# Twelve attention tasks per layer become eight: the context chunk's task of a head is joined to that of its second latent chunk

**Trace summary.** How to read it: one execution, slowest core, us unless ns; L and a number is a source line. 1 busy time by engine, 2 the same in 40 slices (tenths; PEclk the granted TensorE clock), 3 DMA queues, 4 the chain that set the end, 5 groups by cost and what they waited for, 6 DMA issues and landing times.

```text
span 1298.2 us, 20192 instructions
## 1 busy us (share of the span) xinstructions
PE 1279.7 (99%) x7608; PEld 1233.7 (95%) x7608; DVE 1082.1 (83%) x2016; ACT 653.5 (50%) x1106; POOL 183.7 (14%) x187
## 2 busy tenths in 40 slices
PE   7999999999999999999999999999999999999997
PEld 5999889999999999999999988999999999999997
DVE  6899878778987999999968998887888899999533
ACT  5643556555566454543374335655455654554332
POOL 0077000002210000001103910000042000000110
PEclk9999999999999999999999999999999999999999
DMA  9566436444443444458735662564435244444431
GB/s 361 196 231 211 147 121 218 166 158 134 147 146 117 144 162 151 158 187 278 234 114 181 210 211 84 179 220 144 141 130 195 82 166 143 163 134 165 151 126 58
DMA packets 60481, 216.26 MB, mean 167 GB/s; under 512 B 7104, under 2 KB 9408, under 8 KB 58848
## 3 DMA queue, kind: packets, MB, share of 16 engines
q1 hardware_dynamic: 56224, 199.38, 44.6%
q0 software_dynamic: 4016, 15.39, 3.8%
q10 hardware_dynamic: 144, 0.20, 0.0%
HBM read 211.17 MB, written 3.77 MB: 166 GB/s over the span
## 4 chain that ended last, share of the span: by engine, by line
PE 81%; DVE 11%; ACT 5%; issue 2%; DMA 1%; SPq 0%; DVEq 0%; ACTq 0%
PE acc L1003 24%; PE acc L1005 24%; PE acc L1004 24%; DVE cv L1947 2%; DVE wl L1766 2%; PE mix L1172 1%; PE mix L1200 1%; ACT hh L1385 1%; DVE junk_late L1855 1%; ACT th L1396 1%; PE mix L1266 1%; DMA x<-in_xp_dram 1%; PE mix L1186 1%; DVE ee L2085 1%; DVE hl L1771 1%
## 5 line engine op out<-in xcount | busy, mean ns | idle before, releaser
L1003 PE MATMUL acc<-hh,wh 128*128 128x384 f32 x1519 | 515.9, 340 | 1.3 <-DVE hl L1771 0.6
L1005 PE MATMUL acc<-hh,wl 128*128 128x384 f32 x1519 | 507.9, 334 | 0.0
L1004 PE MATMUL acc<-hl,wh 128*128 128x384 f32 x1519 | 507.7, 334 | 0.0
L1766 DVE TENSOR_TENSOR wl<-raw,wh 128x1024 fp32r<-128x1024 f32 (+1 forms) x276 | 341.9, 1240 | 70.0 <-ACT wh L1360 68.9
L1360 ACT ACTIVATE wh<-raw 128x1024 fp32r<-128x1024 f32 (+1 forms) x276 | 286.8, 1040 | 129.4 <-PE acc L1005 126.7
L1003 PEld LDWEIGHTS acc<-hh,wh 128*128 128x128 f32 x1519 | 285.3, 188 | 8.4 <-issue 3.1
L1004 PEld LDWEIGHTS acc<-hl,wh 128*128 128x128 f32 x1519 | 285.3, 188 | 1.5
L1005 PEld LDWEIGHTS acc<-hh,wl 128*128 128x128 f32 x1519 | 285.2, 188 | 0.0
L1947 DVE SCALAR_TENSOR_TENSOR cv<-acc,prm,cv 128x1 f32<-128x1 f32 (+1 forms) x416 | 153.7, 411 | 9.0 <-ACT cv L1523 1.9
L1005 PE MATMUL acc<-ah,wl 128*128 128x384 f32 x352 | 117.6, 334 | 0.0
L1003 PE MATMUL acc<-ah,wh 128*128 128x384 f32 x352 | 117.6, 334 | 0.0
(11 more groups left out here) (315 smaller groups left out, 1691.5 us busy)
## 6 DMA issues: line engine op xcount, KB each, us to landing
raw<-in_wstream_dram SPq DMA_DIRECT2D x248, 512.0 KB, 3.5
rawm<-in_wstream_dram SPq DMA_DIRECT2D x80, 512.0 KB, 4.2
raw<-in_wstream_dram SPq DMA_DIRECT2D x32, 448.0 KB, 3.5
head<-in_whead_dram SPq DMA_DIRECT2D x8, 1024.0 KB, 15.1
rowf<-runs_dram POOLq DMA_DIRECT2D x12, 256.0 KB, 4.3
rowb<-runs_dram POOLq DMA_DIRECT2D x12, 256.0 KB, 4.8
crow_late<-in_cvec_rows_dram POOLq DMA_DIRECT2D x2, 1024.0 KB, 6.5
crow<-in_cvec_rows_dram POOLq DMA_DIRECT2D x2, 1024.0 KB, 5.3
```

Of the source, the lines that this page charges most:

```text
L1003: mm(out, sh, mhi, start=start, stop=False)
L1004: mm(out, sh, mlo, start=False, stop=False)
L1005: return mm(out, sl, mhi, start=False, stop=stop)
L1766: tt(wl[:, s, 0:n], raw[:, raw_slot(u), 0:n], wh[:, s, 0:n].bitcast(F32), ALU.subtract).then_inc(lo_done, 1)
```

**Old kernel.**

| What | Value |
|---|---|
| time, median of three runs (lowest to highest) | 1299.09 us (1298.81 to 1299.22) |
| the profiled execution's own time | 1300.03 us |
| its span in the profile | 1298.2 us |
| TensorE busy (PE) | 1279.7 us, 99% |
| VectorE busy (DVE) | 1082.1 us, 83% |
| ScalarE busy (ACT) | 653.5 us, 50% |
| between 150 and 170 us: PE, DVE, ACT busy of 20 us | 20.00, 18.29, 12.93 us |
| the same between 190 and 210 us | 20.00, 16.36, 12.77 us |

**Task.**

```python
scale = ATT_QK_DIM ** -0.5                                   # ATT_QK_DIM = 64
s = jnp.einsum('bqhmd,bkhmd->bhmqk', qi, k) * scale          # m: the two maps
p = jax.nn.softmax(s, axis=-1)
a = p[:, :, 0] - lam * p[:, :, 1]
o = jnp.einsum('bhqk,bkhd->bqhd', a, v)                      # then RMSNorm per head
```

**Modification.** Tasks become (head, chunks): chunk 0 alone, then chunks 1 and 2 together, so that there are eight per layer, in slots 0 to 7. The context chunk's scores go to the last quarter of the two score banks and its weights to `sqa` and a new tile; it has four maxima, exponentials and sums beside those of chunk 1, and one transpose and copy with it. The values of the context chunk of a head are computed with those of the next head's chunk 0, in a bank of their own. The maxima of both maps are taken by one instruction. The rotations move to slots 0 to 5. What follows attention keeps its slots (`SLOT_X` is 14).

```diff
-NATT = HEADS * NCH
+TASKS = tuple((h, chunks) for h in range(HEADS) for chunks in ((0,), (1, 2)))
+NATT = len(TASKS)
+VALUES = tuple(([(i, TASKS[i][1][0])] if i < NATT else []) + ([(i - 1, 2)] if i and i % 2 == 0 else [])
+               for i in range(NATT + 1))
-ROTATE_SLOTS = (0, 1, 2, 3, 5, 6)
+ROTATE_SLOTS = (0, 1, 2, 3, 4, 5)
...
+        def score_banks(t):
+            if t < 2:
+                return mix5[:, 0:PAST + LAT], mix6[:, 0:PAST + LAT]
+            return mix5[:, LAST], mix6[:, LAST]
+        def value_bank(t):
+            return (mix5, mix7, mix6)[t][:, LAST]
...
             def scores(l, i):
-                if t == 0:
+                if i % 2 == 0:
                     pe.wait_ge(qk_done, count(l, 2 * HEADS, 2 * h + 1))
                 if i:
-                    pe.wait_ge(exp_done, count(l, NATT, i - 1))
+                    pe.wait_ge(exp_done, count(l, HEADS * NCH, last_part(i - 1)))
+                for t in chunks:
+                    nk, k0 = (PAST + LAT, 0) if t < 2 else (SEQ, PAST + CTX0)
+                    for m_, out in enumerate(score_banks(t)):
+                        q = slice(QK * m_, QK * m_ + QK)
+                        last = mm(out, qt[q, h, CHUNK0[t]:CHUNK0[t] + P], kt_[q, h, k0:k0 + nk], start=True, stop=True)
                 last.then_inc(s_done, 1)
...
             def transposes(l, i):
-                for b in range(n):
+                for b in range(3):
                     last = nc.tensor.transpose(mix7[:, P * b:P * b + P], pr[:, i % 2, 0, P * b:P * b + P], ident)
+                if i % 2:
+                    last = nc.tensor.transpose(mix7[:, LAST], weight_tiles(i, 2)[0], ident)
...
             def softmax_max(l, i):
-                nc.vector.reduce_max(mxb[:, i % 2, 0:1], mix5[:, 0:nk], AX.X)
-                step.then(nc.vector.reduce_max(mxb[:, i % 2, 1:2], mix6[:, 0:nk], AX.X))
+                for n, t in enumerate(TASKS[i][1]):
+                    both = mixes[:, 0:2, 0:PAST + LAT] if t < 2 else mixes[:, 0:2, LAST]
+                    last = nc.vector.reduce_max(mxb[:, i % 2, 2 * n:2 * n + 2], both, AX.X)
+                step.then(last)
...
             def softmax_mix(l, i):
+                for j, t in enumerate(chunks):
+                    dve.wait_ge(exp_done, count(l, HEADS * NCH, NCH * h + t))
+                    step.then(nc.vector.reciprocal(rcp[:, 2 * j:2 * j + 2], rsm[:, i % 2, 2 * j:2 * j + 2]))
+                    step.then(tt(rcp[:, 4 + j:5 + j], rcp[:, 2 * j + 1:2 * j + 2], nlam[:, :], ALU.mult))
+                    p0, p1 = weight_tiles(i, t)
+                    step.then(ts(p1, p1, rcp[:, 4 + j:5 + j], None, ALU.mult))
+                    last = stt(out=p0, in0=p0, scalar=rcp[:, 2 * j:2 * j + 1], in1=p1, op0=ALU.mult, op1=ALU.add)
+                last.then_inc(a_done, 1)
```

More of the change, by code:

```diff
@@ L221, with last_part @@
 TAB_FIRST = TAB["le"][0]
-NATT = HEADS * NCH
+TASKS = tuple((h, chunks) for h in range(HEADS) for chunks in ((0,), (1, 2)))
+NATT = len(TASKS)
+VALUES = tuple(([(i, TASKS[i][1][0])] if i < NATT else []) + ([(i - 1, 2)] if i and i % 2 == 0 else [])
+               for i in range(NATT + 1))
+NVAL = len(VALUES)
+def last_part(i):
+    return NCH * TASKS[i][0] + TASKS[i][1][-1]
 NY = NCH * SSD_G
@@ L369, in build @@
             pr = sb("pr", [P, 2, 2, PAST + LAT], where=a)
-            at_ = sb("at", [P, 2, PAST + LAT], where=a)
+            at_ = sb("at", [P, 2 * (PAST + LAT) + P], where=a)
+            prc = sb("prc", [P, P], where=a)
         with ExitStack() as a:
@@ L421, in build @@
         eal = sb("eal", [P, 16])
[L422 to L426, removed]
+        mxb = sb("mxb", [P, 2, 4])
+        nmb = sb("nmb", [P, 2, 4])
+        rsm = sb("rsm", [P, 2, 4])
+        oss = sb("oss", [P, HEADS * NCH])
+        rcp = sb("rcp", [P, 6])
         dtv = sb("dtv", [P, 48])
@@ L444, in build @@
         misc = ctx.enter_context(nc.psum_tensor("misc", [P, 512], F32))
-        mix5 = ctx.enter_context(nc.psum_tensor("mix5", [P, 512], F32))
-        mix6 = ctx.enter_context(nc.psum_tensor("mix6", [P, 512], F32))
-        mix7 = ctx.enter_context(nc.psum_tensor("mix7", [P, 512], F32))
+        mixes = ctx.enter_context(nc.psum_tensor("mixes", [P, 3, 512], F32))
+        mix5 = mixes[:, 0, :]
+        mix6 = mixes[:, 1, :]
+        mix7 = mixes[:, 2, :]
         dtc = gates[:, 13, :]
@@ L453, in build, with weight_tiles, turned @@
         mz = misc[:, 0:T]
+        LAST = slice(3 * P, 4 * P)
+        def score_banks(t):
+            if t < 2:
+                return mix5[:, 0:PAST + LAT], mix6[:, 0:PAST + LAT]
+            return mix5[:, LAST], mix6[:, LAST]
+        def weight_tiles(i, t):
+            if t < 2:
+                return pr[:, i % 2, 0, :], pr[:, i % 2, 1, :]
+            return sqa[:, 0:P], prc[:, :]
+        def turned(i):
+            a0 = (PAST + LAT) * (i % 2)
+            return at_[:, a0:a0 + P * (3 if i % 2 == 0 else 4)]
+        def value_bank(t):
+            return (mix5, mix7, mix6)[t][:, LAST]
         SUM_BANKS = (misc, mix5)
@@ L803, in _ @@
                         load_rows(l, ROW_SLOTS.index(u - MIX0))
-                    if u == MIX0 + NATT + 2:
-                        pool.wait_ge(av_done, count(l, NATT, NATT - 1))
+                    if u == MIX0 + SLOT_X:
+                        pool.wait_ge(av_done, count(l, NVAL, NVAL - 1))
                         pool.wait_ge(k_out, 16 * (l + 1))
@@ L1158, in scores @@
             def scores(l, i):
-                h, t = divmod(i, NCH)
-                nk, k0 = (PAST + LAT, 0) if t < 2 else (SEQ, PAST + CTX0)
-                if t == 0:
+                h, chunks = TASKS[i]
+                if i % 2 == 0:
                     pe.wait_ge(qk_done, count(l, 2 * HEADS, 2 * h + 1))
@@ L1167, in scores @@
                 if i:
-                    pe.wait_ge(exp_done, count(l, NATT, i - 1))
[L1170 to L1173, removed]
+                    pe.wait_ge(exp_done, count(l, HEADS * NCH, last_part(i - 1)))
[4 more added lines that the diff above has]
+                        last = mm(out, qt[q, h, CHUNK0[t]:CHUNK0[t] + P], kt_[q, h, k0:k0 + nk], start=True, stop=True)
                 last.then_inc(s_done, 1)
             def transposes(l, i):
-                n = 3 if i % NCH < 2 else 1
                 pe.wait_ge(a_done, count(l, NATT, i))
@@ L1184, in transposes @@
                     pe.wait_ge(scale_ready, KT // 2)
-                for b in range(n):
+                for b in range(3):
                     last = nc.tensor.transpose(mix7[:, P * b:P * b + P], pr[:, i % 2, 0, P * b:P * b + P], ident)
+                if i % 2:
+                    last = nc.tensor.transpose(mix7[:, LAST], weight_tiles(i, 2)[0], ident)
                 last.then_inc(tr_done, 1)
             def values(l, i):
-                h, t = divmod(i, NCH)
                 if i == 0:
                     pe.wait_ge(v_in, count(l, NCH, NCH - 1))
-                pe.wait_ge(at_done, count(l, NATT, i))
-                pe.wait_ge(exp_done, count(l, NATT, min(i + 1, NATT - 1)))
+                pe.wait_ge(at_done, count(l, NATT, min(i, NATT - 1)))
+                pe.wait_ge(exp_done, count(l, HEADS * NCH, last_part(min(i + 1, NATT - 1))))
                 if i:
[L1197 to L1201, removed]
+                    pe.wait_ge(o_done, count(l, NVAL, i - 1))
+                for n, t in VALUES[i]:
+                    h = TASKS[n][0]
+                    tiles = (0, 1, 2) if t < 2 else (3,)
+                    for b, v in enumerate(tiles):
+                        last = mm(value_bank(t), turned(n)[:, P * v:P * v + P], vv[:, v, P * h:P * h + P],
+                                  start=(b == 0), stop=(b == len(tiles) - 1))
                 last.then_inc(av_done, 1)
@@ L1210, in chunk @@
                 else:
-                    pe.wait_ge(o_done, count(l, NATT, NATT - 1))
+                    pe.wait_ge(o_done, count(l, NVAL, NVAL - 1))
                 for j in range(4):
@@ L1269, in mixers @@
             def mixers(l, s):
-                if 2 <= s < NATT + 2:
+                if 2 <= s < NVAL + 2:
                     values(l, s - 2)
@@ L1288, in mixers @@
                     if s == SLOT_X:
-                        pe.wait_ge(exp_done, count(l, NATT, NATT - 1))
+                        pe.wait_ge(exp_done, count(l, HEADS * NCH, last_part(NATT - 1)))
                     chunk(l, s - SLOT_X)
@@ L1563, in probabilities @@
             def probabilities(l, i):
-                nk = PAST + LAT if i % NCH < 2 else SEQ
                 act.wait_ge(nm_done, count(l, NATT, i))
@@ L1569, in probabilities @@
                     act.wait_ge(a_done, count(l, NATT, i - 2))
[L1570 to L1573, removed]
+                n = 0
+                for t in TASKS[i][1]:
+                    for out, bank in zip(weight_tiles(i, t), score_banks(t)):
+                        last = af(out, bank, ACT.Exp, bias=nmb[:, i % 2, n:n + 1], scale=SCALE,
```

(34 more changed lines are left out.)

**Estimate beforehand.** The prediction took TensorE, busy without a gap in the mixer stage, as the bound. Next to nothing gained and 3.5 us of waits per layer, 7 us for two layers, gave 1306.0 us, between 1300.0 and 1311.0.

**Outcome.** Change in run time: +0.39%.

The changed kernel takes 1303.93 us (median of six runs, 1303.58 to 1305.61), the kernel before 1299.09 us beside it: 1.0039 times as long, with a 95% interval of 1.0029 to 1.0049, or 4.84 us more.

What follows compares the result with a forecast made beforehand.

Steps and rivals of the forecast that it cites:

- TensorE would wait there: After slots 1, 3 and 5, TensorE waits for rotated keys: 1.6, about 1.4 and 1.0 us, some 4 us per layer.
- The sum for the first wait: Slot 1: later scores, maxima and context weights make keys ready at about 156.0 us; TensorE, there at 154.4, waits 1.6 us.
- its 3.5 us: Mixer stage: net loss per layer, some 4 us of waits less a little for the joined maxima; 7 us for two layers.
- The rotations' new places: Slots 0 to 5, kernel before: a rival claimed packing rotations there costs by itself, 1301 us or more; no chance given.
- The rival: Slots 0 to 5: VectorE's total work costs the time; shuffles ahead or behind both give about 1309 us; no chance given.
- The way in which the forecast could have come out on the other side: VectorE delays other work with two units of slack, waits vanish, shorter transposes and fewer switches leave 1298.3 us; faster 0.09.
- what TensorE saves: Attention: perhaps 0.1 us of TensorE per head; no product is taken away, so next to nothing gained.

**Why the prediction was right, and which term it mis-sized.**

**Main cause: six waits of TensorE for rotated keys.** With two slots per head instead of three, the scores of heads 1, 2 and 3 come right after the slot (the mixers' work between two units of the weight stream) in which VectorE rotates their keys, and that slot has become the heavier one. The prediction said that TensorE would wait there, 1.6, 1.4 and 1.0 us per layer. The trace has 1.24, 1.28 and 1.04 us in the first layer and 7.1 us in all six waits, where 7 us were forecast. With the rotations alone put one slot earlier (and behind the time-step work in slot 2) these waits are gone and the kernel takes 1296.92 us instead of 1303.93 (the kernel before, beside them, 1299.30 and 1299.09 us).

**The sum for the first wait.** The forecast let the keys of head 1 come 0.42 + 0.5 + 1.06 = 1.98 us later, for the longer scores, the second pair of maxima and the context chunk's weights. Counted from the first scores of the stage they came 154.78 - 138.30 = 16.48 us after, where they had come 154.01 - 138.88 = 15.13 us after: 1.35 us later, since the joined scores add 0.22 us instead of 0.42 and the joined maxima some 0.3 us instead of 0.5. The forecast took 0.5 us per layer off its three waits, as a round figure for the joined maxima; that its 3.5 us agree so closely with the 3.56 us measured is in part luck.

**The rotations' new places were not the cause by themselves.** The kernel before with only the rotations moved took 1299.17 us, against 1299.30; but this moves head 3's rotations alone, as the others keep their slots. It takes both, the earlier need and the late end of the keys: the values of slot 2, which the scores follow, end 152.76 + 0.83 - 138.30 = 15.29 us after the first scores, so that keys at 15.13 us, as before, would have come just in time, and keys at 16.48 us did not. This is worked out from the rows; no run has one of the two without the other.

**It is VectorE's order, not its load.** Two shuffles more behind the key rotation left the waits at 7.1 us and the time at 1304.60 us; the same two ahead of it made the waits 12.9 us and the time 1313.25 us. The rival, that VectorE is overloaded in these slots, would have made both alike. The way in which the forecast could have come out on the other side, VectorE putting off work that has slack, did not happen: in the trace VectorE keeps the program's order, and the rotation comes last in its slot. With the rotations moved by hand the time does come out below that of before.

**The term that was mis-sized: what TensorE saves.** The prediction put it at "perhaps 0.1 us of TensorE per head", next to nothing, and so arrived at 1306.0 us. Without the waits the mixer stage of a layer is 84.34 us instead of 85.74, so 1.40 us are saved per layer and 0.35 us per head, 2.8 us in all. Summed over the layer, each group of products counted from its first recorded start to that of the next group, the scores take 0.70 us less, the values 0.44 us less and the weight stream, which is interrupted less often, 0.35 us less; the transposes take 0.10 us more. The scores of a second latent chunk and of its context chunk, for example, take 1.07 us joined and 0.85 + 0.42 us apart. With the context chunk's scores put behind the transposes, and VectorE's work unchanged, the stage was 85.76 us and the time 1299.85 us, against 1299.24 us for the kernel before: it is the grouping of TensorE's products that saves, and not the fewer VectorE instructions.

Each wait also moves the scores by 0.07 us more than its idle time, because without a wait they start that much ahead of the modelled end of the values: 6 x 0.07 = 0.4 us. So the account is 7.1 + 0.4 - 2.8 = 4.7 us, beside 4.84 us measured.

The mistake was to read TensorE's busy row, 85.74 of 85.74 us, as work that can't shrink. The same 518 recorded products show 84.31 us busy, of 84.34 us, once the scores are joined and nothing waits. The Trainium skill says on the page "Perfetto Trace Analysis", section "Tensor Engine Instruction (MATMUL, LD_WEIGHTS)", that TensorE's end times are estimated from the size of an instruction. By that, a full busy row can hold gaps; this case's trace agrees, with 1.40 us per layer saved out of a stretch that shows no idle time. The starts tell more than the busy row.

**What to carry to other kernels.**

When tasks are merged, look for the result that the next task needs and that the heavier task now makes last: one slot less of slack turned six free rotations into 7.1 us of waits, and the same rotations one slot earlier cost nothing. Where TensorE is the bound, a merge can pay although no product goes: larger and fewer groups saved 0.35 us per head here. Read this from the distances of the starts, not from busy time, and over the whole stage: a change of the order inside one slot moved time between the groups on both sides of it.

**What the runs showed of the hardware that was not expected.**

With two shuffles more ahead of the keys, the time rose by 9.3 us while the waits grew by 5.8 us. TensorE's granted clock explains most of the rest. That run, first layer (us, PE, PEld, DVE, ACT and POOL busy with counts, granted clock, DMA share, GB/s):

```profile
core 0: us, PE busy (x) PEld busy (x) DVE busy (x) ACT busy (x) POOL busy (x), PEclk, DMA share, GB/s
153.20:155.50 2.30, 0.10 (x1) 0.00 (x0) 2.10 (x8) 0.91 (x1) 0.00 (x0) 0.95 0.00 0
155.50:156.50 1.00, 1.00 (x4) 0.51 (x4) 0.00 (x0) 0.00 (x0) 0.00 (x0) 0.50 0.00 0
...
157.50:158.50 1.00, 1.00 (x6) 1.00 (x5) 0.96 (x3) 0.26 (x1) 0.00 (x0) 0.50 0.00 0
...
159.50:162.60 3.10, 3.10 (x21) 3.10 (x20) 2.92 (x9) 3.05 (x9) 0.00 (x0) 1.00 0.53 167
```

TensorE had waited 2.20 us. Then the clock was at 0.50, the lower of its two levels (1.2 GHz), for about 3 us, and the scores that follow took longer:

```profile
155.50 1.65 PE L1208 MATMUL mixes<-kt,qt 64*128 64x384 f32 x4 [2.20 <-DVE kt L2021]
```

They take 1.65 us here against 0.92 after the change as made, where TensorE had been idle for 1.24 us; there the clock reads 1.00 from 150 to 190 and from 770 to 820 us, over all six waits. The stretch from these scores to the next values is 162.65 - 155.50 = 7.15 us; the same slot of the second layer, where TensorE had been idle for 2.19 us and the clock stayed at 1.00, has 796.81 - 791.12 = 5.69 us, so the slow clock cost about 1.5 us. A wait of 1.99 us in the second layer was followed by a clock of 0.57 as well, and its slot took 7.96 us against 6.31 us for the same slot of the first layer, some 1.6 us more. The two falls are about 3 us, which with 5.8 us of waits makes nearly all of the 8.9 us by which that run's span (1311.0 us) exceeds the one after the change. Of the six waits in that run, 1.99 to 2.24 us, only these two were followed by a fall, and the longest were not among them; what decides it was not tried.

The score instructions, each on 64 rows, begin in pairs: in the recorded starts the two of a pair are 6 to 7 ns apart, and the next pair follows 0.10 us or more later (joined scores, run with the earlier rotations). So the 0.22 us that the context chunk adds to a joined group are two such steps and not four products in a row.
